# The conditioning product of a decoder layer: all TensorE tiles as undivided fp32 in four column bands

### What is the reference?

```python
mod = (jax.nn.silu(c) @ w_ada + b_ada).reshape(bsz, N_MOD, 1, D_MODEL)
sh1, sc1, gt1, sh2, sc2, gt2 = (mod[:, 0], mod[:, 1], ..., mod[:, 5])
hn = _rmsnorm(x, g_norm1) * (1.0 + sc1) + sh1
q, k, v, xl, gl = jnp.split(hn @ w_in, ...)
mix = jnp.concatenate([attention(q, k, v), lru(xl) * gelu(gl)], -1) @ w_out
x = x + gt1 * mix
hn2 = _rmsnorm(x, g_norm2) * (1.0 + sc2) + sh2
u = causal_conv(hn2 @ w_up)
x = x + gt2 * ((gelu(ug) * uv) @ w_down)
```

### Which lines change?

The kind "ada" in halves is gone: groups 8 to 11 and 20 to 23 take the way of groups 0 to 7. The halves of the conditioning vector (`c_hl`) and the constant `pairs` go with it, both PSUM banks 4 and 5 are set to zero at the start, and `make_short` picks the bank of a short result so that none is filled again before the plan's place of its reader.

```diff
-STRIPS = tuple(range(8))
 def mod_kind(g):
-    return "col" if g in COLS else "strip" if g in STRIPS else "ada"
+    return "col" if g in COLS else "ada"
 def halved(kind):
-    return kind not in ("col", "strip")
+    return kind not in ("col", "ada")
-ROWS = {"ada": 4, "strip": 98, ...
+ROWS = {"ada": 98, ...
-LOS = counted(lambda kind: kind != "strip")
+LOS = counted(lambda kind: kind != "ada")
...
-                bank[kind, g] = 4 if kind not in ("ada", "strip") or u >= START2 and g % 2 else 5
+                bank[kind, g] = 4 if kind != "ada" or u >= START2 and g % 2 else 5
...
-        banks = (6, 7) if e[0] in ("gate_r", "gate_i") else (min((6, 7), key=lambda b: holder[b][1]),)
+        banks = (6, 7) if e[0] in ("gate_r", "gate_i") else (min((6, 7), key=lambda b: (holder[b][2] >= i, holder[b][1])),)
...
                     for j in range(KK):
                         k = KK * part + j
-                        if kind == "ada":
-                            pe.matmul(out, c_hl[:, k, :], hi[:, j, :], start=begin and j == 0, stop=False)
-                        else:
-                            for n in range(2):
-                                pe.matmul(out, standing(kind, k, n), hi[:, j, :], ...)
+                        for n in range(2):
+                            pe.matmul(out, standing(kind, k, n), hi[:, j, :], ...)
                     low_part(u)
                     for j in range(KK):
-                        if kind == "ada":
-                            ins = pe.matmul(ps[0:2, BANK[kind, g], :], c_hl[:, k, 0:2], lo[:, j, :], ...)
-                        else:
-                            ins = pe.matmul(out, standing(kind, k, 0), lo[:, j, :], ...)
+                        ins = pe.matmul(out, standing(kind, k, 0), lo[:, j, :], ...)
...
-                    if kind == "strip":
+                    if kind == "ada":
                         if part == 0:
                             bank_free(kind, g, BANK[kind, g])
                         strip_part(u, kind, g, part)
...
-                ch.link(act.activation(c_act[:], c_raw[:], ACT.Silu))
-                act.activation(c_hl[:, :, 0:2], c_act[:], ACT.Copy).then_inc(sem("c_hi"), 1)
+                act.activation(c_act[:], c_raw[:], ACT.Silu).then_inc(sem("c_ready"), 1)
...
-                dve.memset(ps[:, 5, :], 0.0).then_inc(sem("strip_bank_set"), 1)
+                dve.memset(ps[:, 4:6, :], 0.0).then_inc(sem("strip_bank_set"), 1)
-                dve.wait_ge(sem("c_hi"), 1)
-                dve.tensor_tensor(c_hl[:, :, 2:4], c_act[:], c_hl[:, :, 0:2], ALU.subtract).then_inc(sem("c_ready"), 1)
```

More of the change, by code:

```diff
@@ L78 @@
 for _n, _s in (("tri", P), ("ones", P), ("ident", P), ("score_mask", KB * QN), ("new_mask", NH * NS), ("halo", 1), ("row", 1),
-               ("pairs", 2), ("eights", NS), ("strips", 2)):
+               ("eights", NS), ("strips", 2)):
     C[_n], NCONST = NCONST, NCONST + _s
@@ L102 @@
 WIDE = ("xl", "k", "v")
-ROWS = {"ada": 4, "strip": 98, "q": QS, "gl": QS, "out": QS, "up": QS, "down": QS, "xl": 2 * NS, "k": 2 * NS, "v": 2 * NS}
+ROWS = {"ada": 98, "q": QS, "gl": QS, "out": QS, "up": QS, "down": QS, "xl": 2 * NS, "k": 2 * NS, "v": 2 * NS}
 def parts_of(kind):
@@ L147, in unit @@
                 later(1, "col_bias", g)
-            if kind in ("ada", "strip") and 4 <= g < 8:
+            if kind == "ada" and 4 <= g < 8:
                 later(1, "a1", g - 4)
-            if kind in ("ada", "col", "strip") and g == 19:
+            if kind in ("ada", "col") and g == 19:
                 later(2, "mods")
@@ L382, in make_short @@
 def make_short():
-    short, n, taken, holder = {}, {"act": 0, "dve": 0}, {}, {6: (None, -2), 7: (None, -1)}
-    for e in PLAN:
+    short, n, taken, taken_at = {}, {"act": 0, "dve": 0}, {}, {}
+    holder = {6: (None, -2, -1), 7: (None, -1, -1)}
+    for i, e in enumerate(PLAN):
         made = (READ_IN.get(e[0], e[0]), e[1])
@@ L388, in make_short @@
             n[reader(made)] += 1
-            taken[made] = n[reader(made)]
-    for e in PLAN:
+            taken[made], taken_at[made] = n[reader(made)], i
+    for i, e in enumerate(PLAN):
         if e[0] not in READER:
@@ L393, in make_short @@
         at = len(short)
-        banks = (6, 7) if e[0] in ("gate_r", "gate_i") else (min((6, 7), key=lambda b: holder[b][1]),)
+        banks = (6, 7) if e[0] in ("gate_r", "gate_i") else (min((6, 7), key=lambda b: (holder[b][2] >= i, holder[b][1])),)
+        assert all(holder[b][2] < i for b in banks), "the bank would be read after it is filled again"
         waits = sorted({holder[b][0] for b in banks if holder[b][0]})
         for b in banks:
-            holder[b] = ((reader(e), taken[e]), at)
+            holder[b] = ((reader(e), taken[e]), at, taken_at[e])
         short[e] = (at, banks, waits, taken[e])
@@ L484, in build_program @@
         mod, a1, a2s = sb("mod", [P, 96, 2]), sb("a1", [P, KT, 2]), sb("a2s", [P, KT, 2])
-        c_raw, c_act, c_hl = sb("c_raw", [P, KT, 2]), sb("c_act", [P, KT, 2]), sb("c_hl", [P, KT, 4], F32R)
+        c_raw, c_act = sb("c_raw", [P, KT, 2]), sb("c_act", [P, KT, 2])
         c_all = sb("c_all", [P, 2, KK, CW])
@@ L555, in source @@
                 return weights[kind][COLS.index(g), part]
-            if kind in ("ada", "strip"):
+            if kind == "ada":
                 return weights["ada"][g - sum(n < g for n in COLS), part]
@@ L673, in rows_part @@
                         k = KK * part + j
-                        if kind == "ada":
-                            pe.matmul(out, c_hl[:, k, :], hi[:, j, :], start=begin and j == 0, stop=False)
-                        else:
-                            for n in range(2):
-                                pe.matmul(out, standing(kind, k, n), hi[:, j, :], start=begin and j == 0 and n == 0, stop=False)
+                        for n in range(2):
+                            pe.matmul(out, standing(kind, k, n), hi[:, j, :], start=begin and j == 0 and n == 0, stop=False)
                     low_part(u)
@@ L681, in rows_part @@
                         k = KK * part + j
-                        if kind == "ada":
-                            ins = pe.matmul(ps[0:2, BANK[kind, g], :], c_hl[:, k, 0:2], lo[:, j, :], start=False, stop=last and j == KK - 1)
-                        else:
-                            ins = pe.matmul(out, standing(kind, k, 0), lo[:, j, :], start=False, stop=last and j == KK - 1)
+                        ins = pe.matmul(out, standing(kind, k, 0), lo[:, j, :], start=False, stop=last and j == KK - 1)
                     ins.then_inc(sem("unit_done"), 1)
@@ L781, in turn @@
                     rows, n = ev[EV_OF[kg] % EV], ROWS[kind]
-                    if kg[1] == 0 and kind == mod_kind(0):
+                    if kg == ("ada", 0):
                         pe.wait_ge(sem("con_loaded"), 16)
@@ L785, in turn @@
                         tile = rows[0:n, P * t:P * t + P]
-                        if kind in ("ada", "strip"):
-                            ins = pe.matmul(out[:, 2 * t:2 * t + 2], tile, const("pairs", 2, 4) if kind == "ada" else const("strips", 2, n))
+                        if kind == "ada":
+                            ins = pe.matmul(out[:, 2 * t:2 * t + 2], tile, const("strips", 2, n))
                         elif kind in WIDE:
@@ L1623 @@
                   np.where(seen, 0.0, NEG).transpose(1, 0, 2).reshape(P, KB * QN), np.tile(np.where(row < np.arange(NS), 0.0, NEG), (1, NH)),
-                  np.full((P, 1), float(c > 0)), row, row % 2 == np.arange(2), row % NS == np.arange(NS), row % 32 == np.arange(2)]
+                  np.full((P, 1), float(c > 0)), row, row % NS == np.arange(NS), row % 32 == np.arange(2)]
         masks = np.stack([np.arange(SEQ) >= start, np.arange(SEQ) == start]).astype(f32)
```

### Where does the old version spend its time?

How to read it: one execution, slowest core, us unless ns; L and a number is a source line. 1 busy time by engine, 2 the same in 40 slices (tenths; PEclk the granted TensorE clock), 3 DMA queues, 4 the chain that set the end, 5 groups by cost and what they waited for, 6 DMA issues and landing times.

```text
span 1229.9 us, 15266 instructions; the slowest of 8 cores (1195.8 to 1229.9 us)
## 1 busy us (share of the span) xinstructions
PE 1111.1 (90%) x4948; PEld 709.6 (58%) x4948; DVE 846.3 (69%) x930; ACT 685.5 (56%) x747; POOL 172.6 (14%) x114
## 2 busy tenths in 40 slices
PE   2878789998899998999998889699999999999998
PEld 0424456674477776778774456466665555555554
DVE  0034336788778545666586577789998989887776
ACT  1253363558755212212236776588988788876565
POOL 0000000000001101110000000028655434300000
PEclk9977889998788788889899899899999999999999
DMA  9997975266726464654458789999999999999995
GB/s 288 340 337 251 301 272 171 112 244 218 240 103 226 137 224 168 222 187 156 197 205 274 268 291 341 347 330 347 345 331 347 339 336 347 335 338 347 331 343 218
DMA packets 47581, 330.55 MB, mean 269 GB/s; under 512 B 5656, under 2 KB 5912, under 8 KB 8976
## 3 DMA queue, kind: packets, MB, share of 16 engines
q1 hardware_dynamic: 42912, 312.64, 73.5%
q0 software_dynamic: 3440, 11.61, 3.1%
q10 hardware_dynamic: 1152, 5.33, 1.3%
HBM read 328.14 MB, written 1.41 MB: 268 GB/s over the span
## 4 chain that ended last, share of the span: by engine, by line
PE 55%; DMA 27%; ACT 6%; issue 6%; DVE 5%; DVEq 0%; SPq 0%; ACTq 0%
PE ps L697 16%; PE ps L678 11%; DMA raw<-w_down_t 9%; PE ps L696 7%; DMA raw<-w_up_t 7%; DMA raw<-w_ada_t 7%; PE ps L685 6%; ACT w_hi L911 3%; DVE w_lo L1185 3%; DMA raw<-w_in_t 3%; PE ps L722 2%; PE ps L713 2%; PE ps L844 2%; DMA raw<-w_out_t 2%; PE ps L859 1%
## 5 line engine op out<-in xcount | busy, mean ns | idle before, releaser
L1185 DVE TENSOR_TENSOR w_lo<-raw,w_hi 128x2048 fp32r<-128x2048 f32 x232 | 529.5, 2289 | 165.0 <-ACT w_hi L911 160.8
L911 ACT ACTIVATE w_hi<-raw 128x2048 fp32r<-128x2048 f32 x232 | 443.5, 1913 | 249.7 <-DMA raw<-w_in_t 102.3
L678 PE MATMUL ps<-w_hi,hn 128*74 128x512 f32 x896 | 231.3, 401 | 9.3 <-DVE hn L1469 6.5
L678 PEld LDWEIGHTS ps<-w_hi,hn 128*74 128x74 f32 x896 | 127.9, 146 | 85.3 <-issue 15.2
L697 PE MATMUL ps<-hn,w_hi 128*128 128x512 f32 x512 | 135.8, 422 | 8.7 <-DVE hn L1279 5.6
L685 PE MATMUL ps<-w_lo,hn 128*74 128x512 f32 x448 | 123.2, 397 | 8.4 <-DVE w_lo L1185 8.3
L697 PEld LDWEIGHTS ps<-hn,w_hi 128*128 128x128 f32 x512 | 103.8, 205 | 37.9 <-issue 14.6
L1561 POOL COPY upb<-fvec 128x8 f32<-128x8 f32 x24 | 104.1, 4345 | 124.4 <-DVE uc L1483 111.8
L1178 DVE SCALAR_TENSOR_TENSOR junk<-raw,c_all 128x2048 bf16<-128x2048 f32 x32 | 73.3, 2291 | 35.5 <-DMA raw<-w_ada_cols 30.1
L678 PE MATMUL ps<-w_hi,gated 128*74 128x512 f32 x384 | 96.9, 394 | 0.8 <-ACT w_hi L911 0.8
L685 PEld LDWEIGHTS ps<-w_lo,hn 128*74 128x74 f32 x448 | 62.5, 144 | 55.5 <-issue 21.8
(11 more groups left out here) (243 smaller groups left out, 1159.4 us busy)
## 6 DMA issues: line engine op xcount, KB each, us to landing
raw<-w_up_t SPq DMA_DIRECT2D x96, 1024.0 KB, 20.3
raw<-w_ada_t SPq DMA_DIRECT2D x64, 1024.0 KB, 15.2
raw<-w_down_t SPq DMA_DIRECT2D x48, 1024.0 KB, 22.1
raw<-w_in_t SPq DMA_DIRECT2D x40, 1024.0 KB, 9.4
raw<-w_ada_cols SPq DMA_DIRECT2D x32, 1024.0 KB, 8.4
raw<-w_out_t SPq DMA_DIRECT2D x16, 1024.0 KB, 18.4
x<-x_t ACTq DMA_DIRECT2D x4, 1040.0 KB, 29.9
c_all<-c_rows SPq DMA_DIRECT2D x1, 2048.0 KB, 23.3
```

Source lines behind the costliest of these rows:

```text
L678: pe.matmul(out, standing(kind, k, n), hi[:, j, :], start=begin and j == 0 and n == 0, stop=False)
L911: act.activation(high_of(u)[:], raw[SLOT[u]][:], ACT.Copy).then_inc(sem("hi_made"), 1)
L1185: dve.tensor_tensor(w_lo[SLOT[u]][:], raw[SLOT[u]][:], high_of(u)[:], ALU.subtract).then_inc(sem("lo_made"), 1)
```

### How long did it take before?

| | before |
|---|---|
| median of 3 runs | 1227.89 us (1224.79 to 1229.43) |
| the profiled execution | 1231.4 us |
| its span on the slowest core (5) | 1229.9 us |
| spans of the other cores | 1195.8 to 1218.9 us |
| TensorE busy | 1111.1 us (90%) |
| VectorE busy | 846.3 us (69%) |
| ScalarE busy | 685.5 us (56%) |
| read from HBM | 328.14 MB, 268 GB/s over the span |
| chain that ended last | PE 55%, DMA 27%, ACT 6%, issue 6%, DVE 5% |

### What happened to the run time?

Run time went down by 1.5%.

| | before | after |
|---|---|---|
| median | 1228.66 us (4 runs, 1224.79 to 1236.83) | 1212.22 us (4 runs, 1205.75 to 1215.61) |
| ratio after / before | | 0.9848, 95% interval 0.9808 to 0.9888 |
| span of the profiled execution, slowest core | 1229.9 us | 1212.5 us |
| spans of its other cores | 1195.8 to 1218.9 us | 1190.6 to 1211.1 us |
| TensorE busy | 1111.1 us | 1082.3 us |

By the ratio the change is worth 1.5%, 18.7 us of 1228.66.

The account below looks back on a forecast made before the run. TensorE was taken to bound the kernel until about 700 us, except near 280 to 330 us, and weight loads from about 720. Terms 12, 10, 4 and 0 made 26 us, less 3: 1205 us, 8 in 10 between 1188 and 1224.

Parts of the forecast that it names:

- What bounds the early kernel: Until about 700 us TensorE bounds the kernel, except near 280 to 330 us, where ScalarE and VectorE do.
- Twelve early units at 0.97 us of TensorE, and eight at ScalarE's price: Ahead of 400 us: twelve units save 12 us of TensorE; eight from 280 us save 8 to 15, say 10.
- the 0.89 us assumed: TensorE time of one band unit, from four taking 3.54 us together, against 1.86 us for a halved unit.
- the 3.71 us: Weight copies of 1.91 and 3.71 us were read as standing on the chain in the stretch from 280 us.
- The eight units beside the gate projections: At 640 to 720 us: at most 8 us saved, counted as 4 because loads were already at share 0.79.
- The last four units: Four units in the load-bound stretch, from about 720 us at DMA share 1.00: counted as 0.
- The sum: Whole kernel: 26 us off 1228, less 3 us for units that finish before their load is there, giving 1205 us.
- The clock as the way to the other side: Over the 600 us TensorE bounds: mean clock falls 5%, 30 us go back, ending near 1235 us; slower had chance 0.05.

### Why the prediction landed near the time with the wrong mechanism

The main cause of the measured 1.5% is the work that ScalarE and VectorE lose: 32 copies of 1.9 us and 32 subtractions of 2.3 us. TensorE's shorter work alone brought nothing that could be measured: with the bands on TensorE and both engines' work kept, the kernel took 1225.74 us against 1224.07, and with both engines relieved but TensorE multiplying every filler twice it took 1206.45 us against the same 1224.07. The table has each kernel's ratio to the kernel before, the mean granted clock over the eight cores in the compared runs (0.946 to 0.948 for the kernel before), and the load share as a mean over the cores of the profiled execution. The fillers are the 32 conditioning units that the change moves to the bands.

| kernel | ratio | clock | load share, 275 to 320 us | load share, 630 to 695 us |
|---|---|---|---|---|
| before | | 0.946 to 0.948 | 0.78 | 0.81 |
| the change | 0.9848 | 0.940 | 0.84 | 0.92 |
| bands for all groups, both engines' work kept, TensorE waits for it | 1.0009 | 0.933 | 0.78 | 0.80 |
| the same, TensorE does not wait for it | 1.0005 | 0.930 | 0.78 | 0.81 |
| the change, filler matmuls done twice | 0.9874 | 0.953 | 0.84 | 0.92 |
| bands for all groups, only the copies kept | 0.9926 | 0.934 | 0.80 | 0.87 |
| bands for all groups, only the subtractions kept | 0.9918 | 0.936 | 0.82 | 0.88 |

The copies and the subtractions each carry about half, and the load share rises as they go. Two things stay open. A kernel that keeps a half can also hold its weight buffer longer; where TensorE did not wait, this hold was 8.0 to 10.5 us in all on a core, so by estimate, if all of it reached the end, it would be some 10 of the 18.7 us; what it costs alone was not tried. And the clock moved against TensorE's work each time: what its shorter work would give at a held clock is not shown.

Point by point:

- **What bounds the early kernel.** The prediction said that TensorE bounds it until 700 us, but for a stretch near 280 to 330 us, and so that every microsecond taken from TensorE there is a microsecond of the kernel. This is the step that failed. With TensorE's work shortened alone the ratio was 1.0009 with waits for the kept halves and 1.0005 without. The recurrence's and the norms' steps on ScalarE and VectorE share their queues with the splits, and a buffer of the ring is reloaded only when its unit is done; with the splits gone the load share rose, and the chain near 280 and 303 us waits for loads of the input projection, 8.49 and 9.67 us at a time. The Trainium skill, "Perfetto Trace Analysis", section "Identifying the Most-Contended Engine", says that the share of time in which matmuls are busy is not a good measure of how close TensorE is to its roofline. The runs here measure no roofline, but the share was no guide to the kernel's limit either: doubling the filler matmuls raised it from 89% to 91%, and the ratio stayed at 0.9874.
- **Twelve early units at 0.97 us of TensorE, and eight at ScalarE's price: 12 + 10 = 22 us.** Measured with the 20 units ahead of 400 us alone in bands: 10.3 us (ratio 0.9916). TensorE's 12 us were no gain of their own. The unit itself was priced fairly (mostly 0.97 to 1.01 us on the chain for the 0.89 us assumed); that it would count was the mistake. The subtraction got no price in the sum, though it carries about half of the gain. And of the two copies in the 3.71 us that the prediction read on the chain at 308 us, only the first is of a conditioning unit.
- **The eight units beside the gate projections: 4 us.** Measured with the last 12 units alone in bands, these eight and the four behind the output projection: 8.4 us (ratio 0.9931), twice the term. The prediction took the load share of 0.79 as a ceiling and kept half of TensorE's 8 us; after the change the share there is 0.93 on the slowest core, so the loads had room that the splits had kept from them.
- **The last four units: nothing.** They were not tried apart from those eight. They stand in the stretch where the loads run at a share of 1.00.
- **The sum.** 26 - 3 = 23 us was predicted, 18.7 us measured; 1212.22 us lies inside 1188 to 1224. Two errors of opposite sign, 22 for 10 and 4 for 8, made the total look better than its parts. That is luck.
- **The clock as the way to the other side.** The prediction feared a fall of 5%. With the bands and both engines' work kept it fell from 0.948 to 0.933, and without TensorE's waits from 0.947 to 0.930, 1.5 and 1.7% of itself; with the change it was 0.940, and with the filler matmuls doubled 0.953. The direction was as feared, at about a third of the size. In the kernel without waits the conditioning matmuls were busy 34 us less as a mean over the cores, and all other matmuls 13 us more. Equally, the doubled filler matmuls added 26.2 us of matmuls and only 11.9 us of busy time, which is one reason why they were free. Another is likely, but not shown apart: the chain from 270 to 330 us waits for loads of the input projection for 30% of that stretch after the change and for 14% with the doubled matmuls, so there was slack to use up.

One more thing is needed to read the sizes. The time is that of the slowest core, and the cores differ by 10 to 34 us in one execution of these kernels. The mean span of the eight was 1209.9 us in the profiled run of the kernel before and 1202.5, 1196.1, 1197.6 and 1198.5 us in the four of the kernel after, 11 us less on average; one execution of the kernel before is a thin base for that difference.

### What carries over to other kernels?

When a change lightens three engines at once, price each engine's part by itself, and do not give the gain to the one with the highest busy share: keep the work of the others with a result that nobody reads, and double the work of the one you suspect. If doubling costs nothing, and shortening alone gains nothing, that engine's time is not what the kernel pays for, whatever its share says. Read the granted clock beside both tests, because here it rose with the doubled work and fell with the shortened work, and hid a part of either. Where fp32 weights are split into halves for a product with only two columns, look first at what the splits take from ScalarE and VectorE, since the product itself may be free; and look at the load share beside a full ScalarE or VectorE, as room there is what their relief can use.

### What did the runs show of the hardware that was not expected?

- Added matmuls can pay for themselves in clock. With the filler matmuls issued twice (128 more in the kernel, 256 more records in the trace) the mean granted clock over the eight cores was 0.955 against 0.939 in the profiled executions, and TensorE's busy time rose by 11.9 us for 26.2 us of added matmul time.
- Shortened matmuls can be paid back in clock. With the conditioning matmuls 34 us shorter as a mean over the cores, and the other engines' work kept, the mean granted clock fell from 0.947 to 0.930, all other matmuls took 13 us more, and the kernel's time did not move (ratio 1.0005).
- An in-order queue that waits for a load without doing work cost nothing measurable (ratio 0.9833 with those waits, 0.9848 without), though in the trace of before ScalarE idles 31.7 us between 140 and 400 us in just such waits.
